# A decoder step whose second layer norm is divided anew among GpSimd, VectorE and ScalarE

## The chip, the core and the metric

The program runs on one core of one Trainium2 chip. The metric is the device time of one launch in microseconds (us). The core has five engines with instruction streams of their own: TensorE (PE, with its weight loads as PEld), VectorE (DVE), ScalarE (ACT), GpSimd (POOL) and SyncE (SP, which here only issues DMAs). They meet through semaphores. All of them but SP read and write the on-chip memory SBUF; PE writes its sums into eight PSUM banks, from which DVE and ACT read, and POOL does not.

## The reference

One inference step of a two-layer hybrid decoder over 512 prompt tokens and 64 sample tokens, 576 in all, with a model width of 1024. Each layer is

```python
m = token_mixer(x)                               # pooling, HGRN2 and latent attention, merged by gates
x = layer_norm(DN_ALPHA * x + m, ln1_g, ln1_b)
f = conv_ffn(x)                                  # gated MLP with a causal convolution of width 3
x = layer_norm(DN_ALPHA * x + f, ln2_g, ln2_b)

def layer_norm(x, g, b):
    mu = mean(x, -1)
    var = mean(square(x - mu), -1)
    return (x - mu) * rsqrt(var + LN_EPS) * g + b
```

The change is in the second layer norm of each layer. Its result is the input of the next layer, and after the last layer the output `yT`.

## The kernel before

Everything is held transposed: features lie on the 128 partitions and tokens along the row. The residual stream `xT` (also called `rT`) is eight tiles of 128 features by 576 tokens in float32, named j = 0 to 7 here. The weights are streamed from memory into two slots (`wring`), and PE multiplies. The large products are done with seven half-size products in place of eight, whose sums and differences DVE, ACT and POOL form. The order of each engine's work is the order in which its program is written; only semaphores tie the engines together. The layers are a loop (`Fori`) on each engine.

The second norm (`norm(l, 1)` on DVE, `norm_scale(l, 1)` on ACT, `norm_sum` on PE) goes as follows. While the down projection still runs, POOL adds up the tiles and their squares (`accumulate`, L2766), and PE turns these sums into means over the features by a product with a matrix of 1/1024 (L1463). The mean stands in two PSUM banks, `ln_slot(0)`, the mean of the squares in two others, `ln_slot(1)`. Then ACT squares the mean (L1737), DVE forms the variance (L2193, L2196), and ACT takes its logarithm and an exponential (L1741, L1743), so that 1/sqrt(var) stands in `ln_slot(1)`. In the meantime DVE subtracts the mean from tiles 0 to 4 in place (`centre`, L2187). After that it multiplies tile 0 by 1/sqrt(var) (L2202), centres tile 5, multiplies tile 1, and so on, each operation with one operand in SBUF and one in PSUM. ACT takes each multiplied tile, scales it by `g` and adds `b` (L1747), and counts it in `x_new`. POOL has nothing to do from its last `accumulate` to the next layer.

What waits for this norm: PE's first product of the next layer (`x_pair`, L931) takes the tiles one by one as `x_new` counts them. Each engine adds one to `layer_done` at the end of its layer, and SP waits for all five before it issues the small weights, eight pages of the cache and, behind them, the weight load of the next product (`load(l, 2)`, L729). After the last layer SP issues the output in four DMAs of two tiles each (L893), each as soon as its two tiles are counted.

Of the kernel before, what the change touches and what calls it, by code (L numbers as in the profile page):

```python
# [20 lines left out]
ALU = mybir.AluOpType  # L21
ACT = mybir.ActivationFunctionType
# [3 lines left out]
P = 128  # L26
D_MODEL = 1024
# [8 lines left out]
T = SEQ + SAMPLES  # L36
HALF = T // 2
KD = D_MODEL // P
# [20 lines left out]
S_NEW = 2 * DEC_SEQ  # L59
S_KEYS = PAST_LEN + S_NEW  # L60
N_ATT_BUFS = 4
N_CHUNK = SEQ // CHUNK
LEVELS = (1, 2, 4, 8, 16, 32, 64)
SMALL_LEVELS = 3
# [35 lines left out]
V_PSCALE, V_LB, V_HGN, V_QN, V_KVN = 0, 4, 12, 16, 18  # L100
V_LN1G, V_LN1B, V_LN2G, V_LN2B = 19, 27, 35, 43
V_CW, V_CB = 51, 51 + 3 * 2 * KF
N_VEC = V_CB + 2 * KF
S_POOLW, S_UV, S_VEC = 0, 512, 1024
# [74 lines left out]
ROOT_CKV, ROOT_CQ, ROOT_HG, ROOT_LN1, ROOT_LN2, N_ROOTS = 0, 1, 2, 6, 7, 8  # L179
# [21 lines left out]
def build(nc, xT_in, w_stream, small_in, att_in, const_in, pages_in, kpe_in, page_table, pool_state,  # L201
          hgrn_state, conv_state, yT, ckv_out, kpe_out, pool_out, hgrn_p_out, hgrn_s_out, conv_out):
    with ExitStack() as ctx:
# [3 lines left out]
        def sem(name):  # L207
            return ctx.enter_context(nc.semaphore(name))
# [5 lines left out]
        table = sb("table", DEC_BATCH * N_PAGES, 1, I32)  # L214
        xT = sb("xT", KD * T)[:, :].rearrange("p (k t) -> p k t", k=KD)
# [5 lines left out]
        rT = xT  # L221
# [3 lines left out]
        ln_sq = [kbuf[:, 2 * T:3 * T], kbuf[:, 3 * T:4 * T]]  # L225
# [35 lines left out]
        qn_s = r1[:, o + N_ATT_W + 2 * T:o + N_ATT_W + 2 * T + 4 * SAMPLES].rearrange("p (j t) -> p j t", j=N_PAIRS)  # L261
        probs = [r1[:, o + i * SEQ:o + (i + 1) * SEQ] for i in range(N_ATT_BUFS)]
        probs_t = [r1[:, o + (4 + i) * SEQ:o + (5 + i) * SEQ] for i in range(N_ATT_BUFS)]
        assert o + 8 * SEQ <= KF * T
# [86 lines left out]
        o_mla_flat = o_mla.rearrange("p j t -> p (j t)")  # L351
# [24 lines left out]
        lb_all = sb("lb_all", 8)  # L376
# [19 lines left out]
        vec = small[:, S_VEC:S_VEC + N_VEC]  # L396
# [8 lines left out]
        def att_stat(n, which):  # L405

            c = 4 * (n % N_ATT_BUFS) + which
            return stat[:, c:c + 1]

        def smp_stat(b, which):  # L410

            c = 4 * (N_ATT_BUFS + b % 2) + which
            return stat[:, c:c + 1]
# [42 lines left out]
        def ln_slot(x):  # L456

            b = 4 + 2 * x
            return ps[:, b * 512:(b + 2) * 512]
# [11 lines left out]
        def two(ap):  # L471
            return ap.rearrange("p (a n) -> p a n", a=2)


        def signal(name, per_layer):
            return Signal(sem(name), per_layer)

        const_ready = sem("const_ready")
        x_ready = [sem(f"x_ready{i}") for i in range(KD // 2)]
        table_ready = sem("table_ready")  # L480
        ones_ready = sem("ones_ready")
        lb_ready = sem("lb_ready")
        lb_loaded = sem("lb_loaded")
        lb_exp = sem("lb_exp")
        y_stored = sem("y_stored")
        layer_done = signal("layer_done", 5)
# [23 lines left out]
        tile_dve = signal("tile_dve", DVE_TILES)  # L510
# [11 lines left out]
        roots = signal("roots", N_ROOTS)  # L522
# [75 lines left out]
        mg_product = signal("mg_product", 2 * N_QUADS)  # L598

        sq_r_ready = signal("sq_r_ready", 2 * KD)  # L600
        sum_ready = signal("sum_ready", 2 * 2 * (KD - 2))
        mean_sq_ready = signal("mean_sq_ready", 2)
        ln_mul = signal("ln_mul", 2 * KD)
        ln_centred = signal("ln_centred", 2 * KD)
        y_ready = signal("y_ready", 2 * KD)
        first_taken = signal("first_taken", 4)
        x_new = signal("x_new", 2 * KD)
# [40 lines left out]
        def residual_at(l, which, j):  # L648

            return step_at(l, which, j // 2, (D_12, D_21)[j % 2])  # L650
# [57 lines left out]
        @block.sync  # L708
        def _(sp):
            sp.dma_start(xT[:, 0:2, :], xT_in[:, 0:2, :]).then_inc(x_ready[0], 16)  # L710
            sp.dma_start(lb_all[:, :], small_in[0, :, S_VEC + V_LB:S_VEC + V_LB + 8]).then_inc(lb_loaded, 16)
            sp.dma_start(table[:, :], page_table).then_inc(table_ready, 16)
            sp.sem_inc(layer_done.sem, 1)

            def load(l, n, size=LOAD):
# [63 lines left out]
            with sp.Fori(0, DEPTH) as l:  # L779
                load(l, 0)  # L780
                load(l, 1)
                sp.wait_ge(table_ready, 16)

                sp.wait_ge(*layer_done.at(l, 5))
                sp.dma_start(small[:, :], small_in[bass.ds(l, 1), :, :].rearrange("o p n -> (o p) n")
# [89 lines left out]
                for n in range(N_SLOTS_DOWN, N_LOADS_DOWN):  # L875
                    m, x = divmod(n - N_SLOTS_DOWN, 4)
# [778 lines left out]
        def _(act):  # L1655
# [50 lines left out]
            def scaled_residual(l, j):  # L1706

                act.wait_ge(*residual_at(l, 0, j))
                copy(y_scaled[:, j, 0:T], rT[:, j, :], scale=vec[:, V_LN1G + j:V_LN1G + j + 1]).then_inc(y_ready.sem, 2)
# [24 lines left out]
            def norm_scale(l, which):  # L1734
                rstd = two(ln_slot(1))[:, :, 0:HALF]
                act.wait_ge(*tile_ready.at(l, (TILE_LN1, TILE_LN2)[which] + 1))
                act.activation(two(o_mla_flat[:, 0:T]), two(ln_slot(0))[:, :, 0:HALF], ACT.Square).then_inc(mean_sq_ready.sem, 1)  # L1737
                if which == 0:
                    scaled_residual(l, KD - 1)
                act.wait_ge(*var_ready.at(l, which + 1))  # L1740
                act.activation(rstd, rstd, ACT.Ln).then_inc(logs.sem, 1)  # L1741
                act.wait_ge(*logs.at(l, which + 1))
                act.activation(rstd, rstd, ACT.Exp, scale=-0.5).then_inc(roots.sem, 1)  # L1743
                g, b = ((V_LN1G, V_LN1B), (V_LN2G, V_LN2B))[which]
                for j in range(KD):
                    act.wait_ge(*ln_mul.at(l, which * KD + j + 1))
                    act.activation(xT[:, j, :], rT[:, j, :], ACT.Identity, bias=vec[:, b + j:b + j + 1],  # L1747
                                   scale=vec[:, g + j:g + j + 1]).then_inc(x_new.sem, 1)

            with act.Fori(0, DEPTH) as l:  # L1750
# [66 lines left out]
                for x in range(2):  # L1817
                    for lo, e in ((64, 0), (0, 1)):
                        rows = slice(lo, lo + 64)
                        copy(k96[rows, 2 * x:2 * x + 2, e, :], kpe[rows, 0:SEQ].unsqueeze(1).broadcast_to([64, 2, SEQ]),  # L1820
                             scale=row_mask[rows, x:x + 1]).then_inc(k_rope.sem, 1)
# [212 lines left out]
        def _(dve):  # L2034
# [7 lines left out]
            dve.sem_inc(up_taken.sem, 5)  # L2042
            dve.sem_inc(down_done.sem, 1)

            dve.wait_ge(lb_loaded, 16)
            lbs = lb_all[:, :]
            dve.tensor_tensor(lb_tmp[:, 8:12], lbs[:, 0:4], lbs[:, 4:8], ALU.max).then_inc(lb_ready, 1)
            dve.wait_ge(lb_ready, 1)
# [130 lines left out]
            def norm(l, which):  # L2179
                tile = (TILE_LN1, TILE_LN2)[which]  # L2180
                mean, rstd = [two(ln_slot(x))[:, :, 0:HALF] for x in range(2)]
                mean_sq = two(o_mla_flat[:, 0:T])

                def centre(j):
                    if which == 0:
                        dve.wait_ge(*y_ready.at(l, 2 * j + 2))
                    return dve.tensor_tensor(two(rT[:, j, :]), two(rT[:, j, :]), mean, ALU.subtract)  # L2187

                dve.wait_ge(*tile_ready.at(l, tile + 1))
                dve.wait_ge(*mean_sq_ready.at(l, which + 1))  # L2190
                centre(0).then_inc(ln_centred.sem, 1)
                dve.wait_ge(*tile_ready.at(l, tile + 2))
                dve.scalar_tensor_tensor(out=rstd, in0=rstd, scalar=LN_EPS, in1=mean_sq, op0=ALU.add,  # L2193
                                         op1=ALU.subtract).then_inc(tile_dve.sem, 1)
                dve.wait_ge(*taken_at(l, tile))
                dve.tensor_scalar(rstd, rstd, LN_EPS, None, ALU.max).then_inc(var_ready.sem, 1)  # L2196
                for j in range(1, HK + 1):
                    centre(j).then_inc(ln_centred.sem, 1)
                dve.wait_ge(*roots.at(l, ROOT_LN1 + which + 1))
                for j in range(KD):  # L2200
                    dve.wait_ge(*ln_centred.at(l, which * KD + j + 1))
                    dve.tensor_tensor(two(rT[:, j, :]), two(rT[:, j, :]), rstd, ALU.mult).then_inc(ln_mul.sem, 1)  # L2202
                    if j + HK + 1 < KD:
                        centre(j + HK + 1).then_inc(ln_centred.sem, 1)
                        if j + HK + 2 == KD:
                            dve.sem_inc(tile_dve.sem, 1)
# [528 lines left out]
        def _(pool):  # L2735
# [30 lines left out]
            def accumulate(l, which, j):  # L2766

                c = which * (KD - 2) + j - 1
                pool.wait_ge(*residual_at(l, which, j))
                if j >= 2:  # L2770
                    pool.wait_ge(*sum_ready.at(l, 2 * c))
                pool.tensor_tensor(ln_sum, rT[:, 0, :] if j == 1 else ln_sum, rT[:, j, :], ALU.add
                                   ).then_inc(sum_ready.sem, 1)
                pool.wait_ge(*sq_r_ready.at(l, which * KD + j + 1))
                pool.tensor_tensor(ln_sq_sum, ln_sq[0] if j == 1 else ln_sq_sum, ln_sq[j % 2], ALU.add
                                   ).then_inc(sum_ready.sem, 1)
# [105 lines left out]
            with pool.Fori(0, DEPTH) as l:  # L2882
# [102 lines left out]
                for q in range(N_QUADS):  # L2985
# [12 lines left out]
                    if q >= HK:  # L2998
                        for x in range(2):
                            j = 2 * (q % HK) + x  # L3000
# [28 lines left out]
                for m in range(N_RES):  # L3029
                    if m:  # L3030
                        down_weights(l, m, 3)
                    for j in (2 * m, 2 * m + 1):
                        if j == 2 * m + 1 and m + 1 < N_RES:
                            for i in (1, 2, 4):
                                down_weights(l, m + 1, i)
                        if 1 <= j < KD - 1:
                            accumulate(l, 1, j)
                pool.wait_ge(*mg_t_ready.at(l, HF_X + 4))
                pool.sem_inc(mg_t_ready.sem, 2 * KD - HF_X - 4)
                pool.wait_ge(*mg_s_ready.at(l, WEIGHTS_FROM + HF_WEIGHTS + 8 * N_QUADS))  # L3040
# [195 lines left out]
```

## Time and profile before

| | |
|---|---|
| median of 3 runs | 2261.05 us |
| lowest, highest | 2261.05, 2264.02 us |
| span of the profiled execution, first to last instruction | 2259.3 us |
| PE busy | 2189.4 us (97%) |
| DVE busy | 1202.8 us (53%) |
| POOL busy | 1035.6 us (46%) |
| ACT busy | 524.1 us (23%) |

The profile page gives the span of the execution that it shows and no other time of it; the median of the runs is 1.75 us more than this span, which holds what lies ahead of the first and behind the last instruction. PE is at work nearly all the time, so what costs time is what makes PE wait, and what lies behind its last product. A time in a view is counted from the start of the span. The second norm of the first layer lies at 1119.9 to 1136 us, that of the second layer at 2239.9 to 2256 us.

### The profile page before, as it was taken

The numbers are of one execution on the slowest core, as the hardware profiler recorded it, in microseconds if no ns is written. First come the engines' busy times: TensorE is split into PE (matmuls) and PEld (weight loads), VectorE is DVE, ScalarE is ACT, GpSimd is POOL, SyncE is SP. The second block draws the span as 40 slices with busy tenths as digits, with TensorE's granted clock in tenths as the row PEclk, the third lists the DMA queues.
The fourth block names the chain that finished last, engine by engine and source line by source line (L and its number), as shares of the span: only waits on it lengthen the run. The fifth ranks groups of instructions, "written<-read, shape, count | busy, mean of one in ns | idle before, by whom it ended". The sixth has DMA issues, their size and how long they took to land.

```text
span 2259.3 us, 37087 instructions
## 1 busy us (share of the span) xinstructions
PE 2189.4 (97%) x11824; PEld 1685.7 (75%) x11824; DVE 1202.8 (53%) x2152; ACT 524.1 (23%) x1112; POOL 1035.6 (46%) x1152
## 2 busy tenths in 40 slices
PE   8999999999999999999899999999999999999996
PEld 6775777777777777777676757777777777777775
DVE  2635665333578666661237346743335776666513
ACT  1434353111132001100134343531111410001002
POOL 3000056667665666633330001465676466666251
PEclk9999999999999999999999999999999999999998
DMA  5322113222132222222132221132221322222211
GB/s 208 106 82 66 43 63 114 85 77 81 48 126 75 74 76 88 72 72 77 38 134 88 79 62 42 64 133 72 79 85 56 126 75 74 74 74 71 95 52 42
DMA packets 51616, 183.54 MB, mean 81 GB/s; under 512 B 7234, under 2 KB 27970, under 8 KB 37762
## 3 DMA queue, kind: packets, MB, share of 16 engines
q1 hardware_dynamic: 50882, 178.49, 23.1%
q10 hardware_dynamic: 576, 3.06, 0.3%
q8 instruction: 84, 1.38, 0.3%
q14 instruction: 74, 0.61, 0.1%
HBM read 172.35 MB, written 9.18 MB: 80 GB/s over the span
## 4 chain that ended last, share of the span: by engine, by line
PE 91%; DVE 3%; issue 2%; ACT 1%; POOL 1%; SPq 1%; DMA 1%; DVEq 0%; ACTq 0%
PE ps L1269 25%; PE ps L1151 24%; PE ps L1311 16%; PE ps L910 9%; PE ps L1559 3%; PE ps L942 1%; PE ps L1477 1%; PE ps L1341 1%; PE ps L963 1%; PE ps L951 1%; PE ps L931 1%; PE ps L1091 1%; PE ps L995 1%; PE ps L1463 1%; PE ps L1069 1%
## 5 line engine op out<-in xcount | busy, mean ns | idle before, releaser
L1269 PE MATMUL ps<-lq,mreg 128*128 128x288 f32 x1008 | 251.3, 406 | 0.0
L1269 PEld LDWEIGHTS ps<-lq,mreg 128*128 128x128 f32 x1008 | 191.5, 190 | 52.9
L1669 ACT ACTIVATE r<-ps 128x288 f32<-128x288 f32 (+7 forms) x264 | 112.8, 431 | 477.1 <-PE ps L1151 256.5
L910 PE MATMUL ps<-xT,wring 128*128 128x288 f32 (+2 forms) x704 | 171.9, 406 | 1.4 <-DVE o_mla L2364 1.4
L1269 PE MATMUL ps<-xT,wring 128*128 128x288 f32 x672 | 169.8, 406 | 0.0
L910 PEld LDWEIGHTS ps<-xT,wring 128*128 128x128 f32 x704 | 133.6, 190 | 38.4 <-issue 1.7
L1269 PEld LDWEIGHTS ps<-xT,wring 128*128 128x128 f32 x672 | 127.7, 190 | 35.3
L1151 PE MATMUL ps<-r,kbuf 128*128 128x288 f32 x576 | 143.6, 406 | 0.0
L1151 PEld LDWEIGHTS ps<-r,kbuf 128*128 128x128 f32 x576 | 109.4, 190 | 30.2
L1999 ACT ACTIVATE r<-r 128x592 f32<-128x592 f32 x44 | 30.7, 697 | 427.6 <-DVE r L2669 427.6
L2859 POOL TENSOR_TENSOR kbuf<-o_mla 128x288 f32<-128x288 f32 x42 | 33.3, 792 | 205.8 <-DVE o_mla L2633 205.8
L2758 POOL TENSOR_TENSOR mreg<-vbuf,const 64x512 f32<-64x512 f32 x8 | 8.3, 1032 | 251.8 <-PE ps L1587 243.1
L1669 ACT ACTIVATE o_mla<-ps 128x288 f32<-128x288 f32 (+1 forms) x108 | 45.2, 420 | 328.1 <-PE ps L1311 214.5
L1151 PE MATMUL ps<-xT,wring 128*128 128x288 f32 x448 | 113.4, 406 | 0.3 <-DMA wring<-w_stream 0.3
L2669 DVE SCALAR_TENSOR_TENSOR r<-r,small 128x592 f32<-128x592 f32 x88 | 106.4, 1209 | 12.4 <-DVE r L2666 12.0
L2666 DVE SCALAR_TENSOR_TENSOR r<-r,small 128x592 f32<-128x592 f32 x88 | 104.5, 1187 | 12.4 <-DVE r L2663 10.0
L1151 PEld LDWEIGHTS ps<-xT,wring 128*128 128x128 f32 x448 | 85.0, 190 | 24.6 <-issue 1.3
L1311 PE MATMUL ps<-r,side 128*128 128x288 f32 x372 | 92.7, 407 | 0.8 <-DVE r L2680 0.8
L1269 PE MATMUL ps<-xT,mreg 128*128 128x288 f32 x336 | 88.3, 406 | 0.0
L1269 PE MATMUL ps<-lq,wring 128*128 128x288 f32 x336 | 88.3, 406 | 0.0
L1151 PE MATMUL ps<-lq,r 128*128 128x288 f32 x336 | 87.4, 406 | 0.0
L1311 PEld LDWEIGHTS ps<-r,side 128*128 128x128 f32 x372 | 70.5, 190 | 21.0 <-issue 1.7
(457 smaller groups left out, 4614.7 us busy)
## 6 DMA issues: line engine op xcount, KB each, us to landing
wring<-w_stream SPq DMA_DIRECT2D x100, 1024.0 KB, 4.9
side<-w_stream SPq DMA_DIRECT2D x18, 704.0 KB, 4.6
r<-pages_in SPq DMA_DIRECT2D x80, 128.0 KB, 2.2
vbuf<-w_stream SPq DMA_DIRECT2D x12, 512.0 KB, 3.9
r<-w_stream SPq DMA_DIRECT2D x12, 512.0 KB, 3.6
wring<-w_stream SPq DMA_DIRECT2D x8, 704.0 KB, 4.1
r<-w_stream SPq DMA_DIRECT2D x6, 704.0 KB, 4.2
mreg<-pages_in SPq DMA_DIRECT2D x32, 128.0 KB, 2.0
```

The source lines that it names most:

```text
L910: mm = pe.matmul(out[0:w.shape[-1], a * 512:a * 512 + hi - lo], w, x[:, lo:hi], start=(k == 0), stop=(k == len(pairs) - 1))
L931: mm = pe.matmul(slot(tile + j)[:, a * 512:a * 512 + hi - lo], w, xT[:, k, lo:hi], start=(k == 0), stop=(k == KD - 1))
L942: pe.matmul(att_bank(n)[:, 0:keys], q96[:, j, e, t0:t0 + P], k96[:, j, e, 0:keys], start=True, stop=False)
L1151: mm = pe.matmul(banks[name], ws[:, k * P:(k + 1) * P], xs[:, k, :], start=(k == 0), stop=(k == n - 1))
L1269: mm = pe.matmul(up_sum[name], ws[:, k * P:(k + 1) * P], xs[:, k, :], start=(k == 0), stop=(k == HK - 1))
L1311: mm = pe.matmul(res_bank(which, m, i - 1), ws[:, k * P:(k + 1) * P], x, start=(k == 0), stop=(k == len(xs) - 1))
L1559: mm = pe.matmul(slot(TILE_HI + m)[g:g + rows, part * 256:(part + 1) * 256], xT[:, k, m * P:m * P + rows], w_slot[part][:, k * 256:(k + 1) ...
L1669: return act.activation(out, in_, func, **more)
L1999: act.activation(conv_h[u][0][:, 0:CX - 2], conv_h[u][0][:, 0:CX - 2], ACT.Silu).then_inc(silu_done.sem, 1)
L2666: dve.scalar_tensor_tensor(out=out, in0=src[:, 1:CX - 1], scalar=scalar(col + 2 * KF), in1=out, op0=ALU.mult, op1=ALU.add).then_inc(conv_s ...
L2669: dve.scalar_tensor_tensor(out=out, in0=src[:, 2:CX], scalar=scalar(col + 4 * KF), in1=out, op0=ALU.mult, op1=ALU.add).then_inc(conv_done. ...
L2859: pool.tensor_tensor(up_v[u], up_u2[u], up_p5s[u], ALU.add).then_inc(up_v_ready.sem, 1)
```

## The change

In the second norm only:

- ACT copies the mean out of its PSUM banks into `ln_sq[0]`, a piece of `kbuf` in SBUF, behind the square of the mean.
- POOL centres tiles 5, 6 and 7 with this copy (L3077 of the new program) and then multiplies them by 1/sqrt(var) (L3082).
- ACT's exponential writes 1/sqrt(var) into `o_mla` in SBUF and no longer in place into PSUM.
- DVE forms the variance first, and then centres tiles 0 to 4 from the copy and multiplies them from `o_mla`. It scales tiles 6 and 7 by `g` and `b` itself (L2231 of the new program), once POOL has multiplied them.
- ACT scales tiles 0 to 5 and then counts tiles 6 and 7 in `x_new` for DVE.

To keep the number of semaphores, the two that told of the first loads (`table_ready`, `lb_loaded`) become one, `lists_loaded`, for which SP and DVE wait in full.

```diff
+LN_SUMS = 2 * 2 * (D_MODEL // P - 2)
+LN_SHARED = 3
+LN_LATE = 2
...
@@ ACT: norm_scale @@
                 if which == 0:
                     scaled_residual(l, KD - 1)
+                else:
+                    copy(two(ln_sq[0]), two(ln_slot(0))[:, :, 0:HALF]).then_inc(mean_sq_ready.sem, 1)
...
-                act.activation(rstd, rstd, ACT.Exp, scale=-0.5).then_inc(roots.sem, 1)
+                act.activation(two(o_mla_flat[:, 0:T]) if which else rstd, rstd, ACT.Exp, scale=-0.5
+                               ).then_inc(roots.sem, 1)
                 for j in range(KD):
-                    act.wait_ge(*ln_mul.at(l, which * KD + j + 1))
+                    if which and j >= KD - LN_LATE:
+                        act.wait_ge(*x_late.at(l, j - KD + LN_LATE + 1))
+                        act.wait_ge(*x_new.at(l, 2 * KD + j))
+                        act.sem_inc(x_new.sem, 1)
+                        continue
+                    if which and j >= KD - LN_SHARED:
+                        act.wait_ge(*sum_ready.at(l, LN_SUMS + LN_SHARED + j - KD + LN_SHARED + 1))
+                    else:
+                        act.wait_ge(*ln_mul.at(l, which * KD + j + 1))
...
@@ DVE: norm @@
-                centre(0).then_inc(ln_centred.sem, 1)
+                if which:
+                    mean = two(ln_sq[0])
+                else:
+                    centre(0).then_inc(ln_centred.sem, 1)
...
+                if which:
+                    dve.wait_ge(*mean_sq_ready.at(l, 3))
+                    centre(0).then_inc(ln_centred.sem, 1)
                 for j in range(1, HK + 1):
                     centre(j).then_inc(ln_centred.sem, 1)
                 dve.wait_ge(*roots.at(l, ROOT_LN1 + which + 1))
+                if which:
+                    rstd = two(o_mla_flat[:, 0:T])
+                    for j in range(KD - LN_SHARED):
+                        dve.wait_ge(*ln_centred.at(l, KD + j + 1))
+                        dve.tensor_tensor(two(rT[:, j, :]), two(rT[:, j, :]), rstd, ALU.mult).then_inc(ln_mul.sem, 1)
...
+                    for j in range(KD - LN_LATE, KD):
+                        dve.wait_ge(*sum_ready.at(l, LN_SUMS + LN_SHARED + j - KD + LN_SHARED + 1))
+                        dve.tensor_scalar(xT[:, j, :], rT[:, j, :], vec[:, V_LN2G + j:V_LN2G + j + 1],
+                                          vec[:, V_LN2B + j:V_LN2B + j + 1], ALU.mult, ALU.add
+                                          ).then_inc(x_late.sem, 1)
+                    return
...
@@ POOL: behind the last accumulate @@
+                pool.wait_ge(*mean_sq_ready.at(l, 3))
+                for x in range(LN_SHARED):
+                    j = KD - LN_SHARED + x
+                    pool.wait_ge(*residual_at(l, 1, j))
+                    pool.tensor_tensor(rT[:, j, :], rT[:, j, :], ln_sq[0], ALU.subtract).then_inc(sum_ready.sem, 1)
+                pool.wait_ge(*roots.at(l, ROOT_LN1 + 2))
+                for x in range(LN_SHARED):
+                    j = KD - LN_SHARED + x
+                    pool.wait_ge(*sum_ready.at(l, LN_SUMS + x + 1))
+                    pool.tensor_tensor(rT[:, j, :], rT[:, j, :], o_mla_flat[:, 0:T], ALU.mult).then_inc(sum_ready.sem, 1)
```

DVE before the change, from the variance (L2193, L2196) on; L2187 centres a tile, L2202 multiplies one, `ps` is the PSUM operand:

```order
L2193 SCALAR_TENSOR_TENSOR ps<-ps,o_mla 128x2x288
L2195 REGISTER_ALU
L2196 TENSOR_SCALAR ps<-ps 128x2x288
L2187 TENSOR_TENSOR xT<-xT,ps 128x576 x4
L2202 TENSOR_TENSOR xT<-xT,ps 128x576
L2187 TENSOR_TENSOR xT<-xT,ps 128x576
L2202 TENSOR_TENSOR xT<-xT,ps 128x576
```

DVE of the changed program at the same place; L2201 centres, L2224 multiplies, L2231 scales by `g` and `b`, `kbuf` and `o_mla` lie in SBUF:

```order
L2209 REGISTER_ALU
L2210 SCALAR_TENSOR_TENSOR ps<-ps,o_mla 128x2x288
L2212 REGISTER_ALU
L2213 TENSOR_SCALAR ps<-ps 128x2x288
L2215 REGISTER_ALU
L2201 TENSOR_TENSOR xT<-xT,kbuf 128x576 x5
L2224 TENSOR_TENSOR xT<-xT,o_mla 128x576 x5
L2230 REGISTER_ALU
L2231 TENSOR_SCALAR xT<-xT,small 128x576
```

The first centring stood ahead of the variance and now stands behind it. Three centrings and three multiplications are gone, two scalings are new, and the second operand of the ten that stay has moved from PSUM to SBUF.

POOL before, from its last `accumulate` (L2772, L2775) to the end of the layer:

```order
L2772 TENSOR_TENSOR kbuf<-kbuf,xT 128x576
L2774 REGISTER_ALU
L2775 TENSOR_TENSOR kbuf<-kbuf 128x576
L3040 REGISTER_ALU
L3043 ISA
```

POOL of the changed program, from the last instruction of `accumulate` (L2810) on:

```order
L2810 TENSOR_TENSOR kbuf<-kbuf 128x576
L3077 TENSOR_TENSOR xT<-xT,kbuf 128x576 x2
L3076 REGISTER_ALU
L3077 TENSOR_TENSOR xT<-xT,kbuf 128x576
L3081 REGISTER_ALU
L3082 TENSOR_TENSOR xT<-xT,o_mla 128x576
L3081 REGISTER_ALU
```

Six operations of 128x576, all with both operands in SBUF, now stand where POOL went on to the end of the layer (two more pairs like the last two rows follow).

## Rows read from the trace of the kernel before

**Rows 1.** Timeline around the second norm, layer 1: start, duration, engine, line, operation, idle before.

```profile
2228.21 1.40 POOL L2772 TENSOR_TENSOR kbuf<-kbuf,xT 128x576 f32<-128x576 f32 x1 [16.72 <-DVE xT L2140]
2229.57 1.40 POOL L2775 TENSOR_TENSOR kbuf<-kbuf 128x576 f32<-128x576 f32 x1
...
2241.66 0.65 ACT L1737 ACTIVATE o_mla<-ps 128x576 f32<-128x576 f32 x1 [0.61 <-PE ps L1463]
...
2243.88 0.77 DVE L2196 TENSOR_SCALAR ps<-ps 128x576 f32<-128x576 f32 x1
2244.56 2.74 DVE L2187 TENSOR_TENSOR xT<-xT,ps 128x576 f32<-128x576 f32 x4
2244.68 0.64 ACT L1741 ACTIVATE ps<-ps 128x576 f32<-128x576 f32 x1 [1.06 <-DVE ps L2196]
...
2246.63 0.64 ACT L1743 ACTIVATE ps<-ps 128x576 f32<-128x576 f32 x1
2247.29 0.75 DVE L2202 TENSOR_TENSOR xT<-xT,ps 128x576 f32<-128x576 f32 x1
...
2248.08 0.87 ACT L1747 ACTIVATE xT<-xT,small 128x576 f32<-128x576 f32 x1 [0.82 <-DVE xT L2202]
...
2252.07 3.90 ACT L1747 ACTIVATE xT<-xT,small 128x576 f32<-128x576 f32 x5 [0.46 <-DVE xT L2202]
```

**Rows 2.** Chain of waits from the first layer's end into the second: start, duration, what.

```profile
1133.63 1.61 ACT xT L1747 x2
...
1151.89 4.96 DMA wring<-w_stream
1156.96 1.23 PE ps L1151 x4
```

**Rows 3.** Timeline of PE alone over the same passage.

```profile
1129.03 17.77 PE L931 MATMUL ps<-xT,wring 128*128 128x288 f32 x64 [6.41 <-ACT xT L1747]
...
1156.96 1.23 PE L1151 MATMUL ps<-xT,wring 128*128 128x288 f32 x4 [0.32 <-DMA wring<-w_stream]
```

**Rows 4.** Busy by stretch: length, PE, PEld, DVE, ACT, POOL, clock, DMA share, GB/s.

```profile
1129.00:1131.00 2.00, 1.97 (x4) 1.51 (x5) 2.00 (x4) 1.09 (x2) 0.00 (x0) 0.50 0.00 0
1133.00:1135.00 2.00, 2.00 (x9) 1.55 (x8) 1.72 (x3) 2.00 (x3) 0.00 (x0) 0.98 0.00 0
```

**Rows 5.** Timeline at the start of the launch: PE's same product in the first layer.

```profile
9.43 17.79 PE L931 MATMUL ps<-xT,wring 128*128 128x288 f32 x64 [9.43 <-DMA wring<-w_stream]
```

**Rows 6.** Timeline of a stretch where DVE and POOL both read two SBUF operands.

```profile
373.08 1.12 POOL L2943 TENSOR_TENSOR r<-r,vbuf 128x256 f32<-128x256 f32 x1
...
373.65 1.17 DVE L2519 TENSOR_TENSOR lq<-o_mla,lq 128x576 f32<-128x576 f32 x1
374.17 1.24 POOL L2946 TENSOR_TENSOR r<-vbuf 128x256 f32<-128x256 f32 x1
374.74 1.28 DVE L2520 TENSOR_TENSOR lq<-o_mla 128x576 f32<-128x576 f32 x1
...
375.37 1.24 POOL L2950 TENSOR_TENSOR r<-vbuf,r 128x256 f32<-128x256 f32 x1
375.94 1.28 DVE L2523 TENSOR_TENSOR lq<-o_mla,lq 128x576 f32<-128x576 f32 x1
```

**Rows 7.** Timeline of another stretch: DVE reads PSUM first, then two SBUF operands.

```profile
558.34 1.27 POOL L2939 TENSOR_TENSOR kbuf<-wring 128x512 f32<-128x512 f32 x1
558.84 0.45 DVE L2546 TENSOR_TENSOR side<-r,ps 128x288 f32<-128x288 f32 x1 [1.33 <-PE ps L1151]
...
568.76 0.75 DVE L2588 TENSOR_TENSOR r<-r,side 128x576 f32<-128x576 f32 x1
569.01 1.77 POOL L3004 TENSOR_TENSOR mreg<-mreg,r 128x576 f32<-128x576 f32 x1 [1.77 <-DVE r L2584]
```

**Rows 8.** Output: issues with KB and us to landing; then busy time by stretch.

```profile
yT<-xT SPq DMA_DIRECT2D x4, 576.0 KB, 2.8
2254.00:2256.00 2.00, 0.00 (x0) 0.00 (x0) 0.69 (x2) 1.97 (x3) 0.00 (x0) 0.50 0.99 399
```

More of the change, by code:

```diff
@@ L479, in build @@
         x_ready = [sem(f"x_ready{i}") for i in range(KD // 2)]
-        table_ready = sem("table_ready")
+        lists_loaded = sem("lists_loaded")
         ones_ready = sem("ones_ready")
         lb_ready = sem("lb_ready")
-        lb_loaded = sem("lb_loaded")
         lb_exp = sem("lb_exp")
@@ L600, in build @@
         sq_r_ready = signal("sq_r_ready", 2 * KD)
-        sum_ready = signal("sum_ready", 2 * 2 * (KD - 2))
-        mean_sq_ready = signal("mean_sq_ready", 2)
+        sum_ready = signal("sum_ready", LN_SUMS + 2 * LN_SHARED)
+        x_late = signal("x_late", LN_LATE)
+        mean_sq_ready = signal("mean_sq_ready", 3)
         ln_mul = signal("ln_mul", 2 * KD)
@@ L710, in _ @@
             sp.dma_start(xT[:, 0:2, :], xT_in[:, 0:2, :]).then_inc(x_ready[0], 16)
-            sp.dma_start(lb_all[:, :], small_in[0, :, S_VEC + V_LB:S_VEC + V_LB + 8]).then_inc(lb_loaded, 16)
-            sp.dma_start(table[:, :], page_table).then_inc(table_ready, 16)
+            sp.dma_start(lb_all[:, :], small_in[0, :, S_VEC + V_LB:S_VEC + V_LB + 8]).then_inc(lists_loaded, 16)
+            sp.dma_start(table[:, :], page_table).then_inc(lists_loaded, 16)
             sp.sem_inc(layer_done.sem, 1)
@@ L781, in _ @@
                 load(l, 1)
-                sp.wait_ge(table_ready, 16)
+                sp.wait_ge(lists_loaded, 32)
                 sp.wait_ge(*layer_done.at(l, 5))
@@ L2043, in _ @@
             dve.sem_inc(down_done.sem, 1)
-            dve.wait_ge(lb_loaded, 16)
+            dve.wait_ge(lists_loaded, 32)
             lbs = lb_all[:, :]
@@ L2199, in norm @@
                 dve.wait_ge(*roots.at(l, ROOT_LN1 + which + 1))
+                if which:
[3 more added lines that the diff above has]
+                        dve.tensor_tensor(two(rT[:, j, :]), two(rT[:, j, :]), rstd, ALU.mult).then_inc(ln_mul.sem, 1)
+                    dve.wait_ge(*ln_mul.at(l, 2 * KD - LN_SHARED))
+                    dve.sem_inc(tile_dve.sem, 1)
+                    dve.sem_inc(ln_centred.sem, LN_SHARED)
+                    dve.sem_inc(ln_mul.sem, LN_SHARED)
+                    for j in range(KD - LN_LATE, KD):
[4 more added lines that the diff above has]
+                    return
                 for j in range(KD):
```

## The prediction

> **What bounds the kernel now.** I read the engines' busy time first: PE works for 97% of the span, so only what holds PE up, or lies behind its last product, can move the time. The second norm does both. The timeline around it [rows 1] shows the chain: ACT squares the mean (2241.66), DVE forms the variance (its second step from 2243.88), ACT has the root ready at 2246.63 + 0.64 = 2247.27, DVE multiplies tile 0 from 2247.29 to 2248.04, ACT scales tile 0 from 2248.08, and the last tile is done at 2252.07 + 3.90 = 2255.97. The reader is to see two different ends in it. The next layer's first product waits for tile 0 only: in the first layer PE stands 6.41 us and starts at 1129.03, just after tile 0 [rows 3], and then takes some 2 us for each tile, while ACT delivers one each 0.76 us. The last tile counts where all engines must be through with the layer: for SP's loads [rows 2] and, after the second layer, for the output DMAs.
>
> SP's loads matter little. Behind the last tile (1133.63 + 1.61 = 1135.24) SP issues its other loads until the weight load at 1151.89 [rows 2], and PE waits for that only 0.32 us, at 1156.96 [rows 3]. So the norm's price is tile 0 once (between the layers) and the last tile once (at the end).
>
> **The change part by part.**
>
> *Who shares what.* Before, POOL's last operation ends at 2229.57 + 1.40 = 2230.97 [rows 1], and DVE is alone, with one operand of each operation in PSUM. After, DVE's ten operations read two SBUF operands and POOL's six do too, in the same microseconds. What that costs stands elsewhere in this trace. In [rows 6] both engines run such operations one behind the other, and they take turns: POOL's ends at 374.20, DVE's at 374.82, POOL's at 375.41, DVE's at 376.02, POOL's at 376.61, DVE's at 377.22. Each DVE operation of 576 columns ends 0.61 us after POOL's (0.62, 0.61, 0.61), though it started 0.5 us before that end, and each POOL operation ends 0.59 us after DVE's. None passes the other twice. With an operand in PSUM there is no such wait: the 0.45 us of L2546 lie wholly inside a POOL operation [rows 7]. So the move of the mean and the root into SBUF is what puts DVE in POOL's way.
>
> The Trainium skill has this as a rule (SBUF — State Buffer, "Who interferes with whom"): a VectorE instruction with two SBUF inputs and a GpSimd instruction that reads SBUF exclude each other for a whole instruction, and one with at most one SBUF input does not contend. The trace agrees with the exclusion. The rule does not say who comes next when both are waiting; the first rival below is what follows if it were always VectorE.
>
> *One turn.* POOL's 576 columns behind a DVE operation: L3004 ends at 570.78, and the DVE operation before it at 569.51 [rows 7], so 1.27 us. DVE's 576 columns behind POOL: 0.61 us [rows 6]. A turn is 1.88 us. This pair has no long run in the trace, so I bound it: a turn is not under POOL's own pitch of 1.36 (2228.21 to 2229.57, [rows 1]), as if DVE fitted in beside it, and not over both durations in full, 1.40 + 0.75 = 2.15. I take 1.88, since [rows 6] show just that sum for shorter operations.
>
> *Where it starts.* ACT's square ends at 2242.31. The new copy reads the same bank and size as the square, so I give it 0.65, to about 2242.9; it hides in the 1.06 us that ACT idles before the logarithm [rows 1], and without that cover it would cost its 0.65. POOL's centring of tile 5 (c5) then runs 1.40 us alone, beside DVE's variance, which reads PSUM, to about 2244.3. Taking the first centring (c0) out of the variance's way brings the root forward by some 0.4 us; nothing comes of it, because DVE has its centrings to do first.
>
> *The sequence.* DVE is free for c0 when its variance ends, at about 2244.2, and POOL has the way until 2244.3. From there they alternate: c0 (to 2244.9), c6, c1, c7, c2, then POOL goes straight on to its multiplications, for the root is there by then (2246.9): m5, c3, m6, c4, m7, and only then DVE's m0. Between the end of c5 and the end of m0 lie five POOL operations and six of DVE: 5 x 1.88 + 0.61 = 10.0, so m0 ends at 2254.3. Before it ended at 2248.04. **Tile 0 is 6.25 us late**, because five centrings and one multiplication of DVE each stand behind an operation of POOL of twice their length. POOL is through then; m1 to m4 follow at DVE's own pitch, 2.74 / 4, about 0.67 us.
>
> *The last tile.* ACT scales tile 0 from 2254.3 and six tiles at the pitch that it has at the end of [rows 1]: (3.90 - 0.87) / 4 = 0.76, so tile 5 is done at 2254.3 + 5 x 0.76 + 0.87 = 2259.0. Tiles 6 and 7, which DVE scales (POOL has multiplied both by 2253.7), are done before that, and are only counted behind tile 5. **The last tile is 3.0 us late**, against 2255.97: half of the delay of tile 0 is won back, since ACT and DVE share the scaling.
>
> *Between the layers.* PE starts 6.25 us late. SP's weight load is only 3.0 us late, so the wait of 0.32 goes: 5.93. What is late next is PE itself, as before. A longer stand costs PE's clock nothing more: it is granted 0.50 (1.2 GHz) at first and 0.98 four microseconds later [rows 4], and the same product at the start of the launch, after 9.43 us without work, took 17.79 us against 17.77 [rows 3, 5].
>
> *At the end.* The last output DMA's tiles are 3.0 us late, and a second term comes: before, ACT finished a pair each 1.5 us; now tiles 6 and 7 are counted with tile 5, and two DMAs of 576 KB are issued at once. The transfers already run at 399 GB/s when they overlap [rows 8]; 576 KB are 590 kB and take some 1.4 us at such a rate, and the last lands that much later: 4.4.
>
> *The rest.* The merged semaphore makes DVE wait at the start for a list that it doesn't need, a few instructions ahead of where it waits for the constants' load anyway. ACT, which did 8 scalings, does 6. None of this is on the path.
>
> **Sum.** Own time of the profiled execution: span 2259.3 + 5.93 + 4.4 = 2269.6. The median of the runs is 1.75 above that span, so **2271.4 us**, 0.46% slower. With d for the delay of tile 0 the sum is 2 d - 2.2. The bounds of a turn give d from 3.7 (5 x 1.36) to 7.8 (5 x 2.15 and a full 0.75): 2266.3 to 2274.4.
>
> **The rivals.**
>
> 1. *VectorE always comes first* (not slower). It decides at the moment when both wait: if DVE's next operation goes ahead of POOL's, then after c5 DVE runs c0 to c4 and m0 to m4 without a break, from 2244.3 at 0.67: m0 ends at 2248.3, 0.2 late, and m4 at 2250.9. POOL then does c6, c7, m5, m6, m7 alone, 5 x 1.36, to 2257.7; DVE scales tile 7 to 2258.3, 2.3 late. 2261.05 + 0.2 - 0.32 + 2.3 = 2263.2, no change that can be told. For it: the trace has only short runs of turns with POOL's 576 columns. Against it: three turns in a row in [rows 6], where DVE's next instruction stood ready each time and still came second.
>
> 2. *They don't hinder each other here* (not slower). DVE ends c4 at 2247.6, m0 at 2248.3; POOL ends m7 at 2242.9 + 6 x 1.36 = 2251.1; ACT ends tile 5 at 2253.0, DVE tile 7 at 2252. The last tile is 3.0 early, less 1.4 for the two DMAs; tile 0 is 0.2 late, less 0.32 of PE's wait: 2261.05 - 1.7 = 2259.3. For it: this is what the division of labour would give by busy time. Against it: [rows 6], and that these operands lie in SBUF as those did. The Trainium skill has a sentence that would fit it (Advanced Engine Details and Errata, "Mode Summary"), where only VectorE instructions in a two-port mode and GpSimd block each other; by [rows 6] that is not all.
>
> 3. *Half turns.* POOL's multiplications each wait for a semaphore. If DVE got in two operations for each of POOL's, a round is 1.27 + 1.22, m0 ends at 2250.5 (2.5 late) and tile 5 at 2257.2: about 2266. Nothing in [rows 6] shows POOL that late at its turn: there its next operation stands ready (374.17) before the one ahead has ended (374.20), and a wait for a semaphore that was raised long ago would have to take it over 0.6 us more.
>
> **How the numbers follow.** Forecast 0.77, rival 1 0.08, rival 2 0.09, rival 3 0.06. A measurement of this kernel tells some 0.2% (4.5 us) from no change. The forecast is beyond 2265.6 over all its bounds, and rival 3 just so; the runs before differ by 3 us among themselves, which I leave for the other side: slower 0.78. Rivals 1 and 2 are no change, and part of rival 3: 0.19. Faster by 4.5 us would need more than rival 2 gives: 0.03. The range goes from 2263.0, so that it holds rivals 1 and 3, to 2275.0, above the upper bound; the forecast's own range is 2266 to 2274.5.
>
> **What would show it.** In the second norm of the changed profile, DVE's five centrings (L2201) should take about 1.9 us each in place of 0.75, and POOL's operations (L3077, L3082) should end 1.27 us after one of DVE's; m0 should be the sixth of DVE's ten and end close to POOL's last. PE's wait at the layer's start should be 12.7 us in place of 6.41, at the same clock of 0.50, and the wait of 0.32 gone. The last two output DMAs should be issued together at about 2265 (on the later span) and land 1.4 us apart. The prediction is wrong if L2201 takes 0.75 us beside a busy POOL (rival 2), or if POOL's second centring ends only after DVE's tenth operation (rival 1).

## The result, and the profile after

| | before | changed |
|---|---|---|
| median | 2261.05 us (5 runs, 2260.36 to 2264.02) | 2270.29 us (5 runs, 2269.98 to 2272.41) |
| span of the profiled execution | 2259.3 us | 2268.5 us |

The ratio is 1.0042, 95% interval [1.0031, 1.0054]: the changed kernel is slower by 7 to 12 us. 2271.4 us was forecast, 10.3 us more than before.

The timeline of the changed kernel around the second norm of layer 1 answers to [rows 1] (start, duration, engine, line, operation; L2201 and L3077 centre, L2224 and L3082 multiply, L1761 scales on ACT, L2231 on DVE):

```profile
2246.41 0.65 ACT L1740 ACTIVATE o_mla<-ps 128x576 f32<-128x576 f32 x1 [0.54 <-PE ps L1466]
2246.96 0.65 ACT L1672 ACTIVATE kbuf<-ps 128x576 f32<-128x576 f32 x1
...
2247.68 5.14 POOL L3077 TENSOR_TENSOR xT<-xT,kbuf 128x576 f32<-128x576 f32 x3 [11.88 <-ACT kbuf L1672]
...
2248.86 8.31 DVE L2201 TENSOR_TENSOR xT<-xT,kbuf 128x576 f32<-128x576 f32 x5
2248.99 0.64 ACT L1746 ACTIVATE ps<-ps 128x576 f32<-128x576 f32 x1
...
2250.93 0.65 ACT L1748 ACTIVATE o_mla<-ps 128x576 f32<-128x576 f32 x1
2252.79 5.64 POOL L3082 TENSOR_TENSOR xT<-xT,o_mla 128x576 f32<-128x576 f32 x3
2257.10 4.62 DVE L2224 TENSOR_TENSOR xT<-xT,o_mla 128x576 f32<-128x576 f32 x5
2259.08 4.66 ACT L1761 ACTIVATE xT<-xT,small 128x576 f32<-128x576 f32 x6 [7.50 <-DVE xT L2224]
...
2262.17 1.07 DVE L2231 TENSOR_SCALAR xT<-xT,small 128x576 f32<-128x576 f32 x2 [0.45 <-DVEq L2228]
```

DVE's five centrings take 8.31 us, where four took 2.74 before [rows 1]. The root is there at 2251.58, but DVE's first multiplication starts at 2257.10, because the centrings aren't through. Taken in narrower stretches of the same timeline, the operations take turns:

```profile
2248.86 0.84 DVE L2201 TENSOR_TENSOR xT<-xT,kbuf 128x576 f32<-128x576 f32 x1
2248.86 2.71 DVE L2201 TENSOR_TENSOR xT<-xT,kbuf 128x576 f32<-128x576 f32 x2
2249.04 1.91 POOL L3077 TENSOR_TENSOR xT<-xT,kbuf 128x576 f32<-128x576 f32 x1
...
2250.91 1.91 POOL L3077 TENSOR_TENSOR xT<-xT,kbuf 128x576 f32<-128x576 f32 x1
2251.49 1.95 DVE L2201 TENSOR_TENSOR xT<-xT,kbuf 128x576 f32<-128x576 f32 x1
2252.79 1.91 POOL L3082 TENSOR_TENSOR xT<-xT,o_mla 128x576 f32<-128x576 f32 x1
...
2256.52 1.91 POOL L3082 TENSOR_TENSOR xT<-xT,o_mla 128x576 f32<-128x576 f32 x1
2257.10 1.95 DVE L2224 TENSOR_TENSOR xT<-xT,o_mla 128x576 f32<-128x576 f32 x1
```

DVE's first ends at 2249.70, POOL's 1.25 us later at 2250.95, DVE's second 0.62 later at 2251.57 (2248.86 + 2.71), POOL's 1.25 later at 2252.82, DVE's third 0.62 later at 2253.44, POOL's 1.26 later at 2254.70. POOL's last ends at 2258.43, and DVE's first multiplication at 2259.05.

PE alone, between the layers, answers to [rows 3]; the stretches after it (length, PE, PEld, DVE, ACT, POOL, clock, DMA share, GB/s) to [rows 4]:

```profile
1134.04 18.21 PE L934 MATMUL ps<-xT,wring 128*128 128x288 f32 x64 [12.65 <-ACT xT L1761]
1152.08 7.92 PE L913 MATMUL ps<-xT,wring 128*128 128x288 f32 x32
1159.94 2.15 PE L1495 MATMUL ps<-xT,wring 128*32 128x288 f32 x32
1162.01 2.21 PE L1154 MATMUL ps<-xT,wring 128*128 128x288 f32 x8
```

```profile
1134.00:1136.00 2.00, 1.96 (x4) 1.51 (x5) 1.76 (x3) 2.00 (x3) 0.00 (x0) 0.50 0.00 0
1138.00:1140.00 2.00, 2.00 (x8) 1.48 (x7) 0.00 (x0) 0.00 (x0) 0.00 (x0) 0.76 0.41 95
...
2264.00:2266.00 2.00, 0.00 (x0) 0.00 (x0) 0.00 (x0) 0.00 (x0) 0.00 (x0) 0.50 1.01 403
```

PE stands 12.65 us (6.41 before), starts at the same half clock, and no longer waits for the weight load at L1154. The half clock lasts longer here: from 4 to 6 us after PE's start 0.76 is granted, and 0.98 was before [rows 4].

The output DMAs answer to [rows 8]. The last two are issued together:

```profile
2263.76 0.83 SPq L896 DMA_DIRECT2D yT<-xT  x2
```

For the four DMAs, the time from issue to landing was, before and then in the changed kernel:

```profile
DMA to landing us min/median/max: 2.8/2.8/2.9
DMA to landing us min/median/max: 2.8/2.9/3.9
```

The third lands at 2266.57 and the fourth at 2268.02, 1.45 us later.

Two profiles can be laid side by side by stretches, cut where PE or ACT starts a known instruction:

| stretch, us | before | changed | difference | forecast |
|---|---|---|---|---|
| start of the span to PE's first product | 9.43 | 8.31 | -1.12 | 0 |
| that product, then layer 0 up to the square of the mean in its second norm | 1112.26 | 1112.14 | -0.12 | 0 |
| from there to PE's first product of layer 1 | 7.34 | 13.59 | +6.25 | +6.25 |
| that product | 17.61 | 18.04 | +0.43 | 0 |
| the rest of layer 1, up to the square of the mean | 1095.02 | 1094.33 | -0.69 | -0.32 |
| from there to the end of the span | 17.64 | 22.09 | +4.45 | +4.4 |
| span | 2259.3 | 2268.5 | +9.2 | +10.3 |

### The profile page after: what moved, and what is told of

It reads as the page before. It is cut to its first block, busy times and chain, and to the rows that moved or that the text cites. A ratio compares the mean times of both kernels' runs of the same rounds, so it can differ in the third digit from the quotient of the medians.

```text
span 2268.5 us, 37115 instructions
## 1 busy us (share of the span) xinstructions
PE 2191.2 (97%) x11824; PEld 1687.1 (74%) x11824; DVE 1216.1 (54%) x2144; ACT 522.1 (23%) x1110; POOL 1055.8 (47%) x1164
## 4 chain that ended last, share of the span: by engine, by line
PE 92%; DVE 3%; issue 2%; POOL 1%; ACT 1%; DMA 0%; DVEq 0%; SPq 0%; ACTq 0%
PE ps L1272 25%; PE ps L1154 24%; PE ps L1314 16%; PE ps L913 10%; PE ps L1562 3%; PE ps L934 2%; PE ps L945 1%; PE ps L1480 1%; PE ps L1344 1%; PE ps L966 1%; PE ps L1094 1%; PE ps L954 1%; PE ps L998 1%; PE ps L1466 1%; DVE xT L2201 1%
## 5 line engine op out<-in xcount | busy, mean ns | idle before, releaser
L1154 PE MATMUL ps<-r,kbuf 128*128 128x288 f32 x576 | 143.6, 406 | 0.0
L1154 PEld LDWEIGHTS ps<-r,kbuf 128*128 128x128 f32 x576 | 109.4, 190 | 30.2
L1154 PE MATMUL ps<-xT,wring 128*128 128x288 f32 x448 | 113.4, 406 | 0.0
L1154 PEld LDWEIGHTS ps<-xT,wring 128*128 128x128 f32 x448 | 85.0, 190 | 24.2 <-issue 0.9
L1154 PE MATMUL ps<-lq,r 128*128 128x288 f32 x336 | 87.3, 406 | 0.0
```

What stands on the lines that cost most here:

```text
L1154: mm = pe.matmul(banks[name], ws[:, k * P:(k + 1) * P], xs[:, k, :], start=(k == 0), stop=(k == n - 1))
```

## The experiments

In the table the numbers are us. "Tile 0" and "last tile" count from the start of ACT's square of the mean in the second norm of layer 1: to ACT's start on tile 0, and to the end of the last tile's scaling. "Between" is the third stretch of the table above, "end" the last. The span is given to 0.1 us, so "end" is good to 0.05. Each ratio is to runs of the kernel before in the same series.

| version | tile 0 | last tile | between | end | ratio to before, 95% interval |
|---|---|---|---|---|---|
| before | 6.42 | 14.31 | 7.34 | 17.64 | |
| changed | 12.67 | 17.33 | 13.59 | 22.09 | 1.0042 [1.0031, 1.0054] |
| GpSimd idle | 8.58 | 14.47 | 9.50 | 18.02 | 1.0015 [1.0006, 1.0025] |
| VectorE reads PSUM | 6.59 | 11.25 | 7.51 | 15.99 | 0.9978 [0.9969, 0.9988] |
| only the mean in PSUM | 7.41 | 14.31 | 8.32 | 19.05 | 1.0003 [0.9994, 1.0012] |
| GpSimd in halves | 9.78 | 16.46 | 10.70 | 21.19 | 1.0018 [1.0008, 1.0028] |
| root first | 6.02 | 11.44 | 6.93 | 15.37 | 0.9983 [0.9974, 0.9992] |
| two tiles on GpSimd | 10.93 | 15.76 | 11.85 | 20.35 | one run, 2267.39 us (before: 2262.28) |
| before, again | 6.42 | 14.31 | 7.34 | 17.59 | one run, 2260.90 us (before: 2262.28) |

**GpSimd idle.**

```diff
-LN_SHARED = 3
+LN_SHARED = 0
-                for j in range(1, HK + 1):
+                for j in range(1, KD if which else HK + 1):
                     centre(j).then_inc(ln_centred.sem, 1)
...
-                    dve.sem_inc(ln_centred.sem, LN_SHARED)
-                    dve.sem_inc(ln_mul.sem, LN_SHARED)
```

> GpSimd takes no part in the second norm; VectorE centres and multiplies all eight tiles itself, still from the copy of the mean and the root in SBUF, and still scales the last two. Measured from the start of ScalarE's square of the mean: ScalarE's scaling of tile 0 begins 6.42 us later in the kernel before and 12.67 us in the changed one; the last tile is done 14.31 and 17.33 us later. Theory of turns (VectorE's operations with two SBUF operands and GpSimd's exclude each other, one by one): with GpSimd idle each centring takes 0.75 us again, tile 0 begins after 2.45 (variance done) + 7 x 0.67 + 0.75 + 0.7 = 8.6 us, the last tile is done at 14.4; between the layers 2.2 us late, hardly anything at the end: about 2263. Rival (the SBUF operands are slow in themselves, or the late first centring costs the time, whoever else works): each of the eight centrings takes 1.9 us, tile 0 begins after some 18 us, time about 2280.

Measured: 8.58 and 14.47. The line view of the centrings (minimum, median and maximum in ns):

```profile
L2201 DVE TENSOR_TENSOR xT<-xT,kbuf x16: 749/751/753, 1122.8 to 2249.8; 128x576 f32<-128x576 f32 x16
```

With POOL silent, a centring from SBUF is as fast as one from PSUM was. So an operand in SBUF does not by itself cost anything. The 2.2 us by which tile 0 is still late here come from DVE's eight centrings, which all stand ahead of its first multiplication in this version; the changed kernel has five there.

**VectorE reads PSUM.** All 16 operations stay where the change put them. DVE's second operands move back to PSUM, for which ACT makes the root a second time.

```diff
-        mean_sq_ready = signal("mean_sq_ready", 3)
+        mean_sq_ready = signal("mean_sq_ready", 4)
...
@@ ACT @@
+                if which:
+                    act.activation(rstd, rstd, ACT.Exp, scale=-0.5).then_inc(mean_sq_ready.sem, 1)
...
@@ DVE @@
-                if which:
-                    mean = two(ln_sq[0])
-                else:
+                if not which:
                     centre(0).then_inc(ln_centred.sem, 1)
...
-                    rstd = two(o_mla_flat[:, 0:T])
+                    dve.wait_ge(*mean_sq_ready.at(l, 4))
```

> GpSimd's six operations and VectorE's ten stay as in the changed kernel; only VectorE's second operands go back to PSUM: the mean is read from its bank, and ScalarE makes the root twice, first into SBUF for GpSimd, then into its bank for VectorE. Theory of turns: no VectorE operation here has two SBUF operands, so neither waits for the other: VectorE's centrings 0.75 us each, GpSimd's operations 1.40, tile 0 begins 6.7 us after the square of the mean, the last tile is done at 11.4 (6.7 + 5 x 0.76 + 0.87). Between the layers +0.3 - 0.3, at the end -2.9 + 1.4: about 2259.5 us, no change against the kernel before and 0.5% below the changed one. Rival (GpSimd's reads of the same tensor slow VectorE whatever the second operand, or the shares are simply badly cut): tile 0 stays at 12.7 us and the time at 2270.

Measured: 6.59 and 11.25. Its timeline in the second norm of layer 1 (L2203 centres, L2224 multiplies on DVE):

```profile
2244.78 4.13 POOL L3077 TENSOR_TENSOR xT<-xT,kbuf 128x576 f32<-128x576 f32 x3 [11.88 <-ACT kbuf L1672]
...
2245.96 3.40 DVE L2203 TENSOR_TENSOR xT<-xT,ps 128x576 f32<-128x576 f32 x5
...
2248.86 4.14 POOL L3082 TENSOR_TENSOR xT<-xT,o_mla 128x576 f32<-128x576 f32 x3
2249.31 3.41 DVE L2224 TENSOR_TENSOR xT<-xT,ps 128x576 f32<-128x576 f32 x5
2250.10 4.66 ACT L1763 ACTIVATE xT<-xT,small 128x576 f32<-128x576 f32 x6 [0.88 <-DVE xT L2224]
```

Both engines run at full pace side by side: five of DVE's in 3.40 us (8.31 in the changed kernel), three of POOL's in 4.13 (5.14). This version beats both kernels: it is 0.12 to 0.31% faster than before, a gain of 4.6 us between the medians (2257.59 against 2262.22). Its two stretches and the wait of 0.32 give only 1.8 us of that (+0.17 - 1.65 - 0.32), and about 1.5 was expected, which the interval does not hold. What makes up the rest stays open; the profile can't show it, since it is of the slowest of the ten runs (2261.30 us).

**Only the mean in PSUM.**

```diff
-                if which:
-                    mean = two(ln_sq[0])
-                else:
+                if not which:
                     centre(0).then_inc(ln_centred.sem, 1)
```

> As the changed kernel, but VectorE reads the mean from its PSUM bank; the root stays in SBUF for both engines. Theory of turns: the five centrings are undisturbed (0.75 us each, through 5.9 us after the square of the mean), GpSimd's three take 1.40 each beside them, and only the multiplications take turns: VectorE's first waits for what is left of GpSimd's first, so tile 0 begins at about 7.3 us, and tiles 1 and 2 come 1.9 us apart each; the last tile is done at about 14.3. Time about 2263. Rival (the turns are not tied to the second operand): centrings of 1.9 us and tile 0 at 12.7.

Measured: 7.41 and 14.31. DVE's centrings in the timeline of layer 1, POOL's centrings and multiplications in the line view, then DVE's multiplications:

```profile
2244.70 3.40 DVE L2201 TENSOR_TENSOR xT<-xT,ps 128x576 f32<-128x576 f32 x5
```
```profile
L3075 POOL TENSOR_TENSOR xT<-xT,kbuf x6: 1397/1401/1408, 1121.2 to 2246.2; 128x576 f32<-128x576 f32 x6
```
```profile
L3080 POOL TENSOR_TENSOR xT<-xT,o_mla x6: 1390/1909/1915, 1125.3 to 2250.8; 128x576 f32<-128x576 f32 x6
```
```profile
L2222 DVE TENSOR_TENSOR xT<-xT,o_mla x10: 744/1603/1955, 1125.7 to 2254.0; 128x576 f32<-128x576 f32 x10
```

DVE's centrings have their second operand back in PSUM, and five take 3.40 us beside POOL's, which take 1.40 each. Only the multiplications take turns: POOL's up to 1.91 us, DVE's up to 1.95. The cost follows the operand. That both engines read the same copy is not needed for it: in [rows 6] they read different tiles and took turns as well.

**GpSimd in halves.**

```diff
-                    pool.tensor_tensor(rT[:, j, :], rT[:, j, :], ln_sq[0], ALU.subtract).then_inc(sum_ready.sem, 1)
+                    pool.tensor_tensor(rT[:, j, 0:HALF], rT[:, j, 0:HALF], ln_sq[0][:, 0:HALF], ALU.subtract)
+                    pool.tensor_tensor(rT[:, j, HALF:T], rT[:, j, HALF:T], ln_sq[0][:, HALF:T], ALU.subtract).then_inc(sum_ready.sem, 1)
```

(and the multiplication likewise)

> As the changed kernel, but each of GpSimd's six operations is cut in two of 128x288, twelve in all; the work is the same. Theory of turns: a VectorE operation waits for one GpSimd operation only, now of about 0.66 us, so a turn is 1.27 us in place of 1.88, VectorE's centrings take about 1.3 us each, and tile 0 begins after 2.75 + 5 x 1.27 + 0.61 = 9.7 us; GpSimd is slowed instead, since it must let VectorE in twice as often, and the last tile is done at about 17 us. Time about 2267. Rival (the two share a port in proportion, or GpSimd's work as such slows VectorE): nothing changes for VectorE, its centrings take 1.9 us and tile 0 begins at 12.7 us; time 2270.

Measured: 9.78 and 16.46, where 9.7 and about 17 were expected. DVE's centrings in the line view:

```profile
L2201 DVE TENSOR_TENSOR xT<-xT,kbuf x10: 975/1342/1343, 1127.9 to 2255.4; 128x576 f32<-128x576 f32 x10
```

and POOL's, from its timeline in layer 1:

```profile
2251.08 1.31 POOL L3077 TENSOR_TENSOR xT<-xT,kbuf 128x288 f32<-128x288 f32 x1
2252.34 1.30 POOL L3078 TENSOR_TENSOR xT<-xT,kbuf 128x288 f32<-128x288 f32 x1
```

POOL's starts are 1.26 us apart, against 1.87 with whole operations. The work on both engines is the same and tile 0 comes 2.9 us sooner, since DVE waits for one operation at a time, now of half the length. By the rival, a share in proportion, nothing would have changed.

**Two tiles on GpSimd.**

```diff
-LN_SHARED = 3
+LN_SHARED = 2
-                for j in range(1, HK + 1):
+                for j in range(1, KD - LN_SHARED if which else HK + 1):
```

> As the changed kernel, but GpSimd takes two tiles (6, 7) in place of three, and VectorE centres and multiplies six. Theory of turns, operation by operation: three of GpSimd's four operations fall among VectorE's six centrings, so tile 0 begins at about 10.85 us after the start of the square of the mean (8.58 with none, 12.67 with three tiles), the last tile is done at 15.5 us; of the six centrings two or three take 1.9 us, the others 0.75. Rival (a lasting loss while both work, not tied to single operations): all centrings take 1.9 us and tile 0 begins at 2.65 + 6 x 1.88 + 0.61 = 14.5 us.

Measured: 10.93 and 15.76, where 10.85 and 15.5 were expected. DVE's centrings in the line view, and POOL's multiplications in the timeline of layer 1:

```profile
L2201 DVE TENSOR_TENSOR xT<-xT,kbuf x12: 744/1388/1946, 1124.1 to 2254.7; 128x576 f32<-128x576 f32 x12
```
```profile
2250.58 3.61 POOL L3082 TENSOR_TENSOR xT<-xT,o_mla 128x576 f32<-128x576 f32 x2 [0.79 <-ACT o_mla L1748]
```

Three of the six centrings of a layer take 1.95 us, the other three 0.74 to 0.83, two of these while POOL waits for the root or is through. Tile 0 waits for those operations of POOL that fall among DVE's, as counted; it isn't a lasting slowdown, which would have given 14.5.

**Root first.**

```diff
-                act.activation(rstd, rstd, ACT.Ln).then_inc(logs.sem, 1)
+                log = two(o_mla_flat[:, 0:T]) if which else rstd
+                act.activation(log, rstd, ACT.Ln).then_inc(logs.sem, 1)
...
+                act.activation(rstd, log, ACT.Exp, scale=-0.5).then_inc(roots.sem, 1)
+                if which:
+                    act.activation(log, log, ACT.Exp, scale=-0.5).then_inc(mean_sq_ready.sem, 1)
...
-                for j in range(1, HK + 1):
+                for j in range(1, HK if which else HK + 1):
...
+                        if j == HK:
+                            centre(HK).then_inc(ln_centred.sem, 1)
...
-                pool.wait_ge(*roots.at(l, ROOT_LN1 + 2))
+                pool.wait_ge(*mean_sq_ready.at(l, 4))
```

(with `LN_LATE = 3`, and DVE's second operands in PSUM)

> Built on the version with VectorE's second operands in PSUM. ScalarE writes the logarithm into SBUF, makes VectorE's root in PSUM from it first and GpSimd's in SBUF second; VectorE centres four tiles ahead of its first multiplication in place of five, and scales three tiles (5, 6, 7) in place of two. Theory of turns, no operation waits for a port: counted from the start of the square of the mean, the root is there at 5.2 us, tile 0 begins at 6.0 us (6.59 in that version, 6.42 in the kernel before), the last tile is done at 10.8 us (11.25 and 14.31). Against the kernel before: -0.4 - 0.3 between the layers and about -2.4 at the end, in all about -3 us or -0.14%. Rival (something else than the order on VectorE sets tile 0): tile 0 stays at 6.6 us.

Measured: 6.02 as expected, but 11.44 for the last tile, where 10.8 was expected. The rows of its timeline show most of it:

```profile
2250.70 0.75 DVE L2225 TENSOR_TENSOR xT<-xT,ps 128x576 f32<-128x576 f32 x1
...
2251.91 1.56 DVE L2232 TENSOR_SCALAR xT<-xT,small 128x576 f32<-128x576 f32 x3 [0.45 <-DVEq L2229]
```

DVE stands 0.45 us between its last multiplication and its first scaling, which I had left out. The program there waits for that multiplication and then adds to three semaphores (the last at L2229). With GpSimd idle, where two of these additions are left out, the same stand is 0.17 us, so most of it goes with the additions. The other 0.2 us of the miss stay open. The ratio cannot be told from that of the version where VectorE reads PSUM; in the profiles the order saves 0.6 us between the layers and as much at the end.

**Before, again.** The kernel before without an edit, for a second profile of it.

> The kernel before, unchanged, for a second profile: how far stretches that no edit touches differ from execution to execution. Both theories expect the stretches of the second norm as before (6.42 and 14.31 us, 17.6 us to the end of the span); the start of PE, its first product of each layer and the rest of the layers may differ by 1 to 2 us each, as they do among the versions looked at so far (PE's start at 8.31 to 9.94, the product at 17.0 to 18.6 us). If the kernel before has longer stretches there each time, the version with PSUM operands gains more than its second norm shows for a reason of its own; if not, that part is chance.

Measured: the norm to 0.05 us as in the first profile. PE's start is at 9.76 (9.43), its products 17.33 and 17.49 us (17.62 and 17.61), the rest of layer 1 takes 1094.99 us (1095.02). Over all nine profiles PE starts at 8.31 to 9.94, in no order by the edits, so the 1.12 us in the table of stretches are not the change's. The product of layer 1 takes 17.03 to 18.68 us, and that of layer 0, which lies ahead of everything edited in the norm, 17.10 to 18.63. So the 0.43 us can't be told from chance. The two longest waits of PE ahead of the product (10.91 and 12.65 us) did have long products behind them (18.68 and 18.04), so a small price of a longer wait is not excluded.

Within the rest of layer 1 this kernel varies too, though the sum hardly does. The wait of 0.32 us for the weight load [rows 3] is 1.71 here:

```profile
1158.22 4.14 PE L1151 MATMUL ps<-xT,wring 128*128 128x288 f32 x16 [1.71 <-DMA wring<-w_stream]
```

and a wait of PE further on is 0.48 us in the first profile and 0.21 in this one:

```profile
1418.56 0.27 PE L1069 MATMUL ps<-side 128*32 128x32 f32 x9 [0.48 <-issue]
1419.55 0.27 PE L1069 MATMUL ps<-side 128*32 128x32 f32 x9 [0.21 <-issue]
```

## Why the prediction was right

*One turn* was put at 1.88 us and is 1.87 (2250.91 less 2249.04); with POOL in halves it is 1.26 (2252.34 less 2251.08), so a turn really is one operation of each. *Where it starts*: POOL's first centring was placed 1.24 us after the start of the square (2242.9 less 2241.66) and came 1.27 after it (2247.68 less 2246.41). *The sequence*: DVE's first multiplication was its sixth operation, right behind POOL's last; tile 0 came 6.25 us late, as forecast, in both layers. *The last tile*: 3.02 us late, forecast 3.0. *At the end*: 4.45 us against 4.4. The two DMAs' share of it is the distance from the last tile to the end of the span, 4.76 us after and 3.33 before; it is 4.73 to 4.74 also in the three versions that count tiles 6 and 7 with tile 5 and were free of other differences there (VectorE reads PSUM, only the mean in PSUM, GpSimd in halves), and 3.55 with GpSimd idle, where they come 1.2 us behind it. In the two versions where they come a little behind tile 5 it lies in between: 4.59 with two tiles on GpSimd, 3.93 with the root first. The two DMAs landed 1.45 us apart, where 1.4 was forecast (590 kB at 399 GB/s are in fact 1.48).

*Between the layers* is where the sum is off: 5.93 was forecast. Tile 0 cost the 6.25 us, and the rest of layer 1 gave back 0.69 in place of 0.32. Both profiles run the same PE instructions there, so their starts can be compared one by one. The wait for the weight load went as said, and by L1154 the changed kernel has won 0.39 us. The wait of 0.48 us at L1069 (the rows above) is gone as well, which wins another 0.54. Between 1452 and 1468 us (of the profile before) the half clock lasts longer in the changed profile, while some short waits of PE are gone, which together takes 0.24 back. None of these is a constant of the kernel: the two profiles of the kernel before have 0.32 and 1.71 us at the one wait and 0.48 and 0.21 at the other, and yet the same 1095 us in all. So the term of 0.32 was the number of one execution. The versions have 1094.33 to 1094.67 us in five of them; 1093.07 with two tiles on GpSimd and 1097.01 with only the mean in PSUM lie outside. In the latter a granted clock of 0.57 from 1363 to 1367 us, where the kernel before has full clock, accounts for 1.6 of the 2 us.

That the forecast of the span is only 1.1 us too high is in part luck. By stretches the measured span differs from it by -1.12, -0.12, +0.43, -0.37 and +0.05 us, and apart from the last, which is the norm's own, these are of the size by which the same stretches differ among the nine profiles. The interval of the runs (7 to 12 us) holds the forecast of 10.3, but does not confirm its terms to tenths; the rows of the norm do.

Of the rivals, "VectorE always comes first" and "they don't hinder each other" are ruled out by the rows above, and "half turns" did not occur: POOL was ready at each of its turns.

## What to carry to other kernels

Before work is given to GpSimd beside VectorE, look at how many of VectorE's operands lie in SBUF. With one of them in PSUM the two engines work side by side at full pace; with both in SBUF every VectorE operation may wait for a whole GpSimd operation, and a busy count of the two says nothing. A trace that already holds such a pair somewhere prices it: take the distance from the end of the one to the end of the other.

## What the runs showed of the hardware

While both engines had a next operation ready, they alternated, one instruction each, over twelve operations in a row in each layer. With POOL's of 576 columns, POOL's end 1.25 us after one of DVE's and DVE's 0.62 after one of POOL's; with POOL's of 288 columns a turn of both takes 1.26 us in place of 1.87. The Trainium skill states the exclusion (SBUF — State Buffer, "Who interferes with whom"), and these rows agree. The prediction took the Trainium skill to leave open who comes next; the same section says that the order of issue decides who blocks, and the rows fit that too, since the operations end in the order in which they start. Cutting GpSimd's operations short is a way to let VectorE through: it took 2.9 us off tile 0 here and made the last tile 0.9 us earlier too.

A wait of 12.65 us in place of 6.41 left PE with the same granted clock of 0.50 (1.2 GHz) at its restart. How long it stayed at 0.50 varied: the product took 17.03 us after a wait of 7.39, 18.12 after 8.57, 18.68 after 10.91 and 18.04 after 12.65.
